# Second layer's past rows issued behind the square of tile 6, position constants copied ahead of ScalarE's share of the modulation

### What does this kernel compute?

```python
def trunk(x, c, conv_bufs, dn_bufs, s0s, prm):
    for l in range(DEPTH):                       # DEPTH = 2
        mod = jax.nn.silu(c) @ prm['w_ada'][l] + prm['b_ada'][l]
        sh1, sc1, g1, sh2, sc2, g2 = jnp.split(mod[:, None, :], 6, axis=-1)
        u = x * (1 + sc1) + sh1
        m, cb, db, s = mixer(u, conv_bufs[l], dn_bufs[l], s0s[l], ...)   # past rows: conv_bufs, dn_bufs
        x = layer_norm(DEEPNORM_ALPHA * x + (1 + g1) * m, prm['ln_g'][l, 0], prm['ln_b'][l, 0])
        u = x * (1 + sc2) + sh2
        f = dense_ffn(u, ...) if l == 0 else moe_ffn(u, ...)   # l == 1: router, top 2 of 8 experts
        x = layer_norm(DEEPNORM_ALPHA * x + (1 + g2) * f, prm['ln_g'][l, 1], prm['ln_b'][l, 1])
```

### What was edited?

The two loads of the second layer's past rows are issued behind the square of tile 6, after a wait for the last feed-forward product, where they were issued behind the last function of the norm. The copy of the position constants to IOTA stands ahead of ScalarE's first pair of the second layer's second modulation, where it stood behind the first split of the modulated input.

```diff
@@ ScalarE, step 'nu'
                     act.wait_ge(S("norm_dve"), norm_count(NORM_DVE, which, "uab"))
+                    if which == 2:
+                        act.wait_ge(full[7], base[7] + 1)
+                        act.copy(IOTA[:, :], bank[7][0:TT, P:P + WMAX]).then_inc(read[7], 1)
                     for q in range(QTR):
@@ ScalarE, step 'u' of the second layer's expert input
                         act.activation(UH[:, 2 * q:2 * q + 2, :], U32[:, 2 * q:2 * q + 2, :], ACT.Copy).then_inc(S("uh_made"), 1)
-                        if l == 1 and q == 0:
-                            act.wait_ge(full[7], base[7] + 1)
-                            act.copy(IOTA[:, :], bank[7][0:TT, P:P + WMAX]).then_inc(read[7], 1)
@@ ScalarE, step 'lnm'
                     squares(6, 1)
+                    if s[2] == 1:
+                        act.wait_ge(S("ffn_mm"), FFN_BLOCKS)
+                        past_in(l + 1)
                     act.wait_ge(S("x_added"), (1, 3, 4)[which])
                     squares(7, 1)
...
                     act.activation(LNR[:, :], LNR[:, :], ACT.Exp, scale=-0.5).then_inc(S("ln_rstd"), 1)
-                    if s[2] == 1:
-                        past_in(l + 1)
```

### Where does the old version spend its time?

The page is one execution under the profiler, slowest core; times in us unless marked ns, Lnnn a source line. Parts: engine busy times, 40 slices in busy tenths (PEclk is TensorE's granted clock), DMA queues, the critical chain, the costliest instruction groups (busy, mean ns, idle before and its releaser), DMA issues.

```text
span 1352.1 us, 24868 instructions
## 1 busy us (share of the span) xinstructions
PE 1290.8 (95%) x10528; PEld 1084.0 (80%) x10528; DVE 862.2 (64%) x1343; ACT 590.6 (44%) x775; POOL 54.2 (4%) x104
## 2 busy tenths in 40 slices
PE   6999999999999989889998999999999999999996
PEld 2667797799999957659887999999867787876673
DVE  2677558745444457764867634644655669999896
ACT  1352334453343235233325533343344556777762
POOL 7000030000000000001200000000000000000000
PEclk9999999999999989989998999999999999999998
DMA  9666745955544633556341834634656778999991
GB/s 316 230 227 225 241 150 187 327 185 158 158 160 151 198 123 116 194 162 219 101 159 49 280 95 156 218 118 150 217 182 208 220 239 299 342 334 359 336 341 41
DMA packets 190038, 276.07 MB, mean 204 GB/s; under 512 B 7845, under 2 KB 136127, under 8 KB 184808
## 3 DMA queue, kind: packets, MB, share of 16 engines
q1 hardware_dynamic: 177856, 263.62, 58.4%
q10 hardware_dynamic: 12072, 10.86, 2.8%
HBM read 268.16 MB, written 6.30 MB: 203 GB/s over the span
## 4 chain that ended last, share of the span: by engine, by line
PE 79%; DVE 6%; ACT 2%; issue 2%; DMA 1%; SPq 0%; ACTq 0%; DVEq 0%
PE bank L1073 13%; PE bank L1075 13%; PE bank L1074 13%; PE bank L1103 7%; PE bank L1105 7%; PE bank L1104 7%; PE bank L1143 4%; PE bank L1313 3%; PE bank L1196 2%; PE bank L1694 1%; DVE lo L2458 1%; DMA raw<-in_w_ff_gate_dram 1%; DVE lo_raw L2682 1%; PE bank L1154 1%; PE bank L1492 1%
## 5 line engine op out<-in xcount | busy, mean ns | idle before, releaser
L833 DVE TENSOR_TENSOR lo_raw<-raw,hi 128x2048 fp32r<-128x2048 f32 (+2 forms) x112 | 229.3, 2055 | 99.7 <-ACT hi L1942 61.0
L1942 ACT ACTIVATE hi<-raw 128x2048 fp32r<-128x2048 f32 (+2 forms) x112 | 193.3, 1727 | 113.9 <-PE bank L1105 78.6
L1073 PE MATMUL bank<-UH,hi 128*128 128x288 f32 x704 | 209.3, 297 | 1.6 <-DVE UL L2446 1.4
L1075 PE MATMUL bank<-UL,hi 128*128 128x288 f32 x704 | 207.0, 294 | 0.0
L2458 DVE TENSOR_TENSOR lo<-raw,hi 128x2048 fp32r<-128x2048 f32 (+1 forms) x42 | 95.8, 2281 | 86.6 <-ACT hi L2217 48.7
L1074 PE MATMUL bank<-UH,lo_raw 128*128 128x288 f32 x496 | 146.3, 295 | 0.0
L1073 PEld LDWEIGHTS bank<-UH,hi 128*128 128x128 f32 x704 | 132.0, 188 | 2.3 <-DVE UL L2446 1.8
L1075 PEld LDWEIGHTS bank<-UL,hi 128*128 128x128 f32 x704 | 132.5, 188 | 0.0
L1074 PE MATMUL bank<-UH,lo 128*128 128x288 f32 x432 | 127.4, 295 | 0.0
L1103 PE MATMUL bank<-hi,UGH 128*128 128x512 f32 (+9 forms) x288 | 111.7, 388 | 0.0
L1105 PE MATMUL bank<-hi,UGL 128*128 128x512 f32 (+9 forms) x288 | 107.9, 375 | 0.0
(11 more groups left out here) (509 smaller groups left out, 2690.2 us busy)
## 6 DMA issues: line engine op xcount, KB each, us to landing
raw<-in_w_ada_dram SPq DMA_DIRECT2D x48, 1024.0 KB, 7.3
raw<-in_w_in_dram SPq DMA_DIRECT2D x28, 1024.0 KB, 8.0
raw<-in_w_exp_gate_dram SPq DMA_DIRECT2D x26, 1024.0 KB, 5.5
raw<-in_w_exp_up_dram SPq DMA_DIRECT2D x26, 1024.0 KB, 7.2
raw<-in_w_exp_down_dram SPq DMA_DIRECT2D x16, 1024.0 KB, 5.2
raw<-in_w_exp_down_dram SPq DMA_DIRECT2D x16, 768.0 KB, 4.5
raw<-in_w_ff_gate_dram SPq DMA_DIRECT2D x11, 1024.0 KB, 5.5
raw<-in_w_ff_up_dram SPq DMA_DIRECT2D x11, 1024.0 KB, 5.4
```

Of the source, the lines that this page charges most:

```text
L833: dve.tensor_tensor(lo_x[g % XRAW][:, 0:XG[g][2] * XG[g][3]], x_raw(g), hi_x[g % XSPLIT][:, 0:XG[g][2] * XG[g][3]].bitcast(F32), ALU.subtr ...
L1073: pe.matmul(out, wh, xh, start=start, stop=False)
L1075: return pe.matmul(out, wh, xl, start=False, stop=stop)
L1942: act.activation(hi_x[q][:, 0:XG[g][2] * XG[g][3]], x_raw(g), ACT.Copy).then_inc(S("x_hi_made"), 1)
```

### What were the times without the change?

| what | us |
|---|---|
| time, median of 3 runs (lowest to highest) | 1352.35 (1349.88 to 1355.82) |
| time of the profiled execution | 1353.84 |
| its span | 1352.1 |
| TensorE products busy | 1290.8 (95%) |
| VectorE busy | 862.2 (64%) |
| ScalarE busy | 590.6 (44%) |
| mean granted TensorE clock | 0.979 of full |
| ScalarE's last pair of the modulation made, second layer's input | 489.75 |
| the same, input of the expert step | 719.31 |

### Did it help?

New time over old: 0.9887, so faster.

The kernel with the change took 1336.97 us (median of 4 runs, 1335.84 to 1338.64) against 1351.98 us before (4 runs): a ratio of 0.9887, interval 0.9862 to 0.9912. The profiled execution took 1338.64 us with a span of 1336.8, at a mean granted clock of 0.985.

The account below looks back on a forecast made before the run. TensorE, busy 95% of the span, was taken as the bound, with both parts aimed at its idle places. Gains of 5.5 us (past rows) and 3.5 us (position constants) sum to 9: 1352.35 - 9 = 1343.35, predicted 1343.5 us, range 1338.5 to 1349.5.

Parts of the forecast that it names:

- The wait for the past rows goes, 5.4 us: First layer's end: past rows issued behind the square of tile 6 land near 483.6, so transposes start 5.4 us earlier.
- The load takes its 6.05 us wherever it is issued: Past rows' second load, first layer's end: issued near 477.2 with the same 6.05 us of transfer, it lands about 483.6.
- Without the idle time perhaps 1 to 2 us of clock come back: Behind the past rows' wait: idle time leaves the clock at half speed until about 496; without it perhaps 1 to 2 us return.
- Some is lost later where VectorE leads the chain; I count 5.5: Past rows' half of the change: part of the gain is lost later where VectorE leads; 5.5 us counted.
- The copy of the position constants costs nothing at its new place, and 3.5 us come back: Second layer's second modulation: copied near 712.6 while ScalarE idles, it removes TensorE's 2.67 us wait; with lower clock behind, 3.5 us.
- The other side, where the second layer's chain is paced by VectorE or by weight loads: Second layer's conv, decay and solve: TensorE waits there instead, ScalarE issues delay the mean, time 1354; within 0.5% had chance 0.26.

### Why the time fell below the predicted range

The main cause is that both waits of TensorE went, and with each the half clock that its idle time had brought: the stretch from the conditioning products to the fourth pair of products at the end of the first layer went from 19.05 to 10.79 us (8.3), and the router products from 7.53 to 3.55 (4.0). The forecast had both mechanisms and mis-sized them: it counted 5.5 and 3.5 us, 9 in all, for a time of 1343.5. The measured gain is 15.0 us (ratio 0.9887, 0.9862 to 0.9912), and 13.8 us in a second comparison (0.9898, 0.9880 to 0.9915). With the 12.2 us of the two places the forecast would have been 1340.15, still within its range. The further 1 to 3 us had no term in it, and their cause is open.

- *The wait for the past rows goes, 5.4 us.* Right: 5.80. TensorE was free at the same point of its work, and the rows had landed by then. They were even issued 0.9 us earlier than forecast, as the issues went out before the square of tile 6 had begun, and the squares were not delayed.
- *The load takes its 6.05 us wherever it is issued.* Wrong, and without effect on the sum. Before, SyncE issued two 1 MB blocks of conditioning weights around the two past rows' loads: one at 482.51, the past rows at 482.56 and 482.94, the other at 483.37. With the past rows alone moved behind the square of the mean, about 2 us ahead of those blocks, their bytes had moved within 2.0 us of the second issue, and the kernel took 1343.10 us, as with the earlier place (1342.88). So some 4 of the 6.05 us came from standing among 2 MB of other loads. The Trainium skill, page "DMA: Bandwidth & Descriptors", section "Issuing engines are not separate DMA queues", says that loads issued from different engines run on the same 16 DMA engines and interleave. The trace agrees: 6.05 us for ScalarE's load beside SyncE's 2 MB, at most 2.0 ahead of them.
- *Without the idle time perhaps 1 to 2 us of clock come back.* This term was mis-sized. With both waits kept at full length and TensorE kept busy in them, the same stretch took 15.85 us instead of 19.05: the clock was worth 3.2 us. The row that was read, with the clock at 0.50 from 492 to 496, was only a part. The clock had fallen within the wait and was at half through the transposes and the first products too. The windows of before (the clock is the third number from the end):

```profile
482.00:489.00 7.00, 1.31 (x16) 0.13 (x4) 6.26 (x16) 3.49 (x7) 0.00 (x0) 0.80 0.80 257
489.00:492.00 3.00, 2.97 (x21) 2.02 (x21) 0.79 (x5) 0.75 (x2) 0.00 (x0) 0.50 0.38 158
496.00:501.00 5.00, 5.00 (x26) 2.84 (x25) 0.00 (x0) 0.91 (x4) 0.00 (x0) 0.96 0.00 0
```

Busy time of TensorE in the stretch was 13.33 us before and 10.10 after for the same work.

- *Some is lost later where VectorE leads the chain; I count 5.5.* This is the step that failed: the stretch gave 8.26. The sum of the terms named was 6.4 to 7.4 and was cut on a suspicion that no row bore out. What was lost is 5.80 + 3.20 - 8.26 = 0.74 us, the wait of the first product for the first modulated pair (0.66 in the trace). The other pairs held nothing: the four pairs of products follow each other every 1.8 us, just as they do where the rows come late and TensorE is kept busy until then.
- *The copy of the position constants costs nothing at its new place, and 3.5 us come back.* Right, a little low: 2.67 of wait and 1.3 of clock, 3.98 in the profiled pair. With the past rows alone moved, that stretch took 8.67 us, since the clock fell sooner (0.68 over the stretch, against 0.81 before), so there the second half of the change is worth 5.1. The copy moved alone gave 6.5 us (4.3 to 8.5).
- *The other side, where the second layer's chain is paced by VectorE or by weight loads:* nothing of it was seen. The mixer, the second layer's work between the two places, took 214.6 us in both profiled executions of the whole change and 216.5 before.

The two places make 12.2 us by the profiled pair and 8.3 + 5.1 = 13.4 by the execution where only the past rows had been moved. Both lie within the intervals of both comparisons. The rest, 1 to 3 us, is not settled. The mixer, whose code is the same in all kernels but for the place of the copy, took 211.4 to 216.5 us in eight profiled executions: 216.5, 213.3, 212.8 and 211.5 where the transposes ran late, 216.1, 211.4, 214.6 and 214.6 where they ran early, means of 213.5 and 214.2. So there is no sign that the change speeds it up, but the profile of before was the slowest of them, and that is the 1.9 us by which the two traces differ there. The work ahead of the first place varies too: the conditioning products started between 478.95 and 483.06 us in the eight. The Trainium skill, page "TensorE: Matmul & The Clock Gate", section "Part 1: The HAM clock gate (the "warmup" mystery)", says that the number of slow products at the start of a kernel varies from run to run of the same kernel. The traces show such a variation in the middle of one: for the same products of the mixer TensorE was busy 204.56 us before and 200.56 with the past rows behind the square of the mean. That the past rows alone gave 11.8 us (9.3 to 14.1) where the trace shows 8.3 stays open too. By the mean granted clock of all runs (0.9787 before, 0.9853 with the past rows alone) the missing part would be clock in other stretches (3.8 us, an estimate); in the second comparison of the whole change (0.9815 before, 0.9863 after) the two places alone account for the difference.

### What carries over to other kernels?

Price a wait of TensorE by its length and by the slow products behind it, and read the second from the whole stretch: compare its busy time for the same work at full clock, not one window of it. Here a 5.7 us wait cost 3.2 us more, and a 2.7 us wait 1.2 to 2.4 more. A small load that a stage waits for goes ahead of the large prefetches, wherever its own memory comes free; being ahead of them counted, and issuing it 3.7 us earlier still brought nothing. And a discount for "lost later" needs a row that shows who would take it.

### What did the runs show of the hardware?

Filling an idle TensorE with products that nobody reads made the kernel faster by 5.3 us (ratio 0.9961, 0.9947 to 0.9974), with every transfer issued where it was and both waits kept to their end. Filled too long, by some 7 us in all, it still came out no slower than before (0.9987, 0.9973 to 1.0001).

In each of the three executions in which TensorE stood idle for 2.67 us at the router, the granted clock fell to half within the stretch around it, whose mean clock was 0.81, 0.68 and 0.80. Where TensorE worked through that time, it was 1.00. Before the change the fall came behind the wait, when TensorE had been at work again for over 1 us. Its windows are the wait, the first microsecond behind it, and two more from 722:

```profile
717.60:720.30 2.70, 0.03 (x3) 0.01 (x1) 1.22 (x12) 2.57 (x7) 0.00 (x0) 1.00 0.01 3
720.30:721.30 1.00, 1.00 (x9) 0.98 (x10) 0.00 (x0) 1.00 (x3) 0.00 (x0) 1.00 0.00 0
722.00:724.00 2.00, 2.00 (x9) 1.11 (x6) 0.00 (x0) 0.00 (x0) 0.00 (x0) 0.50 0.00 0
```

So the windows of the wait alone would not have shown its price.

One 128x128 product in f32, which the trace counts as two instructions, took 0.229 us at full clock (46 in 10.54 us).
